# Two transformer layers on eight cores: x loaded once, head statistics on TensorE, numerators doubled, exponentials of denominators later

## The diff under test

- First P: x of each chunk is loaded once (`X0`, eight buffers a chunk) and used for squares and product. The inverse norms for the rotary part come from three matmuls per four heads (`stat4`) with two new selector matrices, and an Ln and Exp of ScalarE (`rstd4`), not by DMA. Queries are stored as 128 rows at a time. Ones are written into the value buffers chunk by chunk. The list's order of items is new (`FIRST`), its durations are new.
- Both P: the rotation's matmul takes a bank of the six for projections instead of bank 7. In the second, the rotary sum of keys is VectorE's instead of GpSimd's.
- First A: the exponential of a denominator comes two units after its logarithm, except in chunks 1 and 4; the 'W' jobs are laid out anew over the chunks.
- Second A: numerators of differential attention are doubled and copied one unit after the last value matmul, ahead of other work of VectorE; logarithms and exponentials are two units apart; the 'S' job comes 21 units after a stream instead of 10; its squares are VectorE's instead of GpSimd's; 'W' jobs come before 'O' jobs in a chunk; the first four queries are loaded in P.
- Casts of the second layer's weights: 24 in the first F, the others 2 in 11 units from unit 24, instead of 3 in 7 from unit 51.

```diff
-    SLOTS = [dict(z=5, st=2, pm=1, SQ=3, R=3, STG=3, zn=1, t=1, x=3), dict(z=5, st=2, pm=1, SQ=3, R=3, STG=3, zn=3, t=2, x=4)]
+    SLOTS = [dict(z=6, st=2, SQ=3, R=3, STG=5, zn=1, t=1, x=3), dict(z=6, st=2, SQ=3, R=3, STG=3, zn=3, t=2, x=4)]
...
-                        self.node('pool' if l else 'dve', 'rope', k, g if l else v, [('t1', k), ('t2', k)])
+                        self.node('dve', 'rope', k, v + N * 0.001, [('t1', k), ('t2', k)])
...
-                    fixed[self.last[s] + LA + 10] = ('S', ci, h)
+                    fixed[self.last[s] + LA + (10 if (ci, h) == (3, 3) else 21)] = ('S', ci, h)
...
-        WGRP = [range(0, 12), range(12, 18), (), range(18, 24)] if l == 0 else [range(24, 33), range(33, 36), range(36, 40), ()]
+        WGRP = [range(0, 4), range(4, 14), range(14, 16), range(16, 24)] if l == 0 else [range(24, 33), range(33, 36), range(36, 40), ()]
...
+            if l == 1:
+                seq.sort(key=lambda j: j[0] == 'O')
...
             if kind == 'B' or (kind == 'A' and h % 2 == 1):
-                self.fin2.setdefault(g + 2, []).append(s)
+                late = 0 if ci in (1, 4) or g + 4 >= self.G else 2
+                self.fexp.setdefault(g + late, []).append(s)
+                self.fin2.setdefault(g + 2 + late, []).append(s)
...
             if kind == 'D':
-                self.dln.setdefault(g + 2, []).append(s)
-                self.drb.setdefault(g + 3, []).append(s)
-                self.dcm.setdefault(g + 7, []).append(s)
-                self.dsq.setdefault(g + 8, []).append(s)
+                self.finn.setdefault(g - 1, []).append(s)
+                for i in range(2):
+                    self.dln.setdefault(g + 2 + i * step, []).append((s, i))
+                self.drb.setdefault(g + 3 + step, []).append(s)
+                self.dcm.setdefault(g + (15 if step else 7), []).append(s)
+                self.dsq.setdefault(g + (16 if step else 8), []).append(s)
+                x = self.jlast['S', ci, h] + 1
+                self.sex.setdefault(x + step, []).append((ci, h))
+                self.smx.setdefault(x + 2 * step, []).append((ci, h))
...
+            def stat4(ci, nm, g):
...
+                e.matmul(o, MAT['four0'], sq[P.sq[parts[0]]][:, 0:N], start=True, stop=False)
+                e.matmul(o, MAT['four1'], sq[P.sq[parts[1]]][:, 0:N], start=False, stop=False)
+                if base == 'uk':
+                    ins = e.matmul(o, MAT['quart'], sqkr[:, 0:N], start=False, stop=True)
+                else:
+                    ins = e.matmul(o, MAT['blk32'], sqr[g][:, 0:N], start=False, stop=True)
+                up(ins, b, k)
...
             for g in range(A.END):
+                for j in A.done_at.get(g, []):
+                    evict(j)
+                for s in A.finn.get(g, []):
...
+                    for b in (0, 1):
+                        e.tensor_copy(numD[h % 2][b][:, :], pb[4 + b][:, :]).then_inc(ACN.h, ACN.up((l, s, 4 + b)))
...
-                for q in range(2):
-                    o = 64 * (j % 2) + 32 * q
-                    e.dma_start(out=r4[g][o:o + 32, 0:N], in_=R[l][P.r[k]][64 * q:64 * q + 32, 0:N]).then_inc(R4[j].h, R4[j].up(k))
...
-                if (g % 8 == 3 if l == 0 else g % 7 in (1, 3, 5) and g > 50) and issued < 66:
+                if (g % 8 == 3 if l == 0 else g % 11 in (2, 8) and g >= 24) and issued < 66:
```

More of the change, by code:

```diff
@@ L104, in proj_items @@
     if l == 0:
[L105 to L111, removed]
+        return [(x[:-1], int(x[-1])) for x in (FIRST if lat else FIRST_CTX)]
     out = [('gq', j) for j in range(4)] + [('gk', 0)] if lat else [('gk', 0)]
@@ L159, in __init__ @@
         ropes = {}
-        for what, k in self.seq['pool' if l else 'dve']:
+        for what, k in self.seq['pool'] + self.seq['dve']:
             if what == 'rope':
-                ropes[k[1]] = k
+                ropes.setdefault(k[1], {})[k[2] in ('gk', 'dk')] = k
         self.rlast = ropes
@@ L171, in graph @@
         lat = 0.15
+        if l == 0:
+            for b in range(1, 4):
+                self.node('dma', 'win', b, 9.0)
         for ci in range(5):
             N = CH[ci][1]
-            mm, a, v, g = N * 0.00046, 0.18 + N * 0.00083, 0.17 + N * 0.00106, 0.2 + N * 0.002
+            mm, a, v, g = N * 0.000475, 0.18 + N * 0.00083, 0.2 + N * 0.00107, 0.2 + N * 0.00205
             nk0, nk = ('P', l, ci), ('P', l, ci + 1)
@@ L204, in graph @@
                     else:
-                        needs = [('xh', (nk0, i)) for i in range(8)] if ci else []
+                        needs = [('xh', (nk0, i)) for i in range(8)] if ci else [('win', {'nq': 1, 'nk': 2, 'nv': 3}.get(nm, 0))]
                     end = 'v' if nm in ('nv', 'uv', 'gv', 'dv') else 'cp' if nm in ('kr', 'uqr') else 'fin'
@@ L309, in order @@
                     late = [r for r in ready if r[0] <= t0 + 0.1]
-                    small = [r for r in late if r[2][0] in ('st', 'pm', 'xst')]
+                    small = [r for r in late if r[2][0] in ('st', 'pm', 'xst', 'st4')]
                     r = min(small or late, key=lambda r: r[1])
@@ L321, in order @@
                 held[take][i] = x
-                own[take][x[1]] = base.get(take, 0) + i
+                (self.turn if x[0] == 'pm' else own[take])[x[1]] = bank[take][i] if take in bank else i
                 if take == 'x':
@@ L495, in __init__ @@
                 at = max(at, lo + i * (u1 - lo) // len(seq))
+                if l == 1 and j[0] == 'O':
+                    at = max(at, u0 + LA + 22)
                 while any(at - 2 < y < at + span + 2 for y in fixed):
@@ L680, in program @@
     zn = ring(114, 3, 1024)
-    XN = {('P', 0): ring(161, 3, 2048, F32)}
     XNO = ring(193, 4, 2048, F32)
-    X0 = ring(63, 8, 2048, F32)
+    X0 = [ring(63, 8, 2048, F32)] + [ring(36 + 6 * c, 3, CH[c][1] * 4, F32) + ring(81 + 6 * c, 3, CH[c][1] * 4, F32) + ring(161, 2, CH[c][1] * 4, F32) for c in range(1, 5)]
     HB0 = [cut(mem(145, 8192), 8), cut(mem(153, 8192), 8)]
@@ L749, in program @@
     RO = sig('ro')
-    STG = [sig(f'stg{i}', 16) for i in range(3)]
-    R4 = [sig(f'r4_{i}', 16) for i in range(4)]
+    STG = [sig(f'stg{i}', 16) for i in range(5)]
+    RS4 = sig('rs4')
     XNL = [sig(f'xnl{i}', 16) for i in range(4)]
@@ L839, in program @@
     NX = {}
[L840 to L843, removed]
     nx_prev = {}
     seen = {}
[L846 to L849, removed]
+    for nk in NORMS:
+        if nk[:2] != ('P', 0):
+            for ph in ('q', 'h'):
+                for k in range(8):
+                    z = len(NX) % 4
+                    NX[nk, ph, k], nx_prev[nk, ph, k], seen[z] = z, seen.get(z), (nk, ph, k)
     HLAST = {}
@@ L1016, in proj, with latent @@
                           'gq': j * 128, 'gk': 512, 'gv': 640, 'dq': 768 + j * 128, 'dk': 1280 + j * 128, 'dv': 1792}[nm]
+                def latent(x, i, w):
+                    need(w, 0)
+                    free(e, P.z[l, ci, x, i], (l, ci, x, i))
                 fill(b, k)
@@ L1051, in stat @@
                 N = CH[ci][1]
-                e.wait_ge(SQS.h, SQS[k])
+                other = {'cq': ('cq', 0), 'uk': ('kr', 0), 'uqn': ('uqr', j // 2)}.get(nm)
+                e.wait_ge(SQS.h, max(SQS[k], SQS[l, ci, *other]) if other else SQS[k])
                 fill(b, k)
@@ L1075, in perm @@
                 free(e, P.z[k], k)
-                fill(7, k)
+                b, key = P.turn[k], ('pm', *k)
+                fill(b, key)
                 src = krr if nm == 'kr' else zr[j] if nm == 'uqr' else zn[P.pm_i[k]]
-                ins = e.matmul(pb[7][:, 0:N], MAT['perm32' if l == 0 else 'perm64'], src[:, 0:N], start=True, stop=True)
-                up(ins, 7, k)
+                ins = e.matmul(pb[b][:, 0:N], MAT['perm32' if l == 0 else 'perm64'], src[:, 0:N], start=True, stop=True)
+                up(ins, b, key)
             for what, k in P.seq['pe']:
@@ L1085, in proj_stage @@
                     stat(*k[1:])
+                elif what == 'st4':
+                    stat4(*k[1:])
                 elif what == 'pm':
@@ L1351, in proj_stage @@
                     rstd(*k[1:])
+                elif what == 'rs4':
+                    rstd4(*k[1:])
                 elif what == 'v':
@@ L1440, in att_stage @@
+                for s, part in A.dln.get(g, []):
+                    ci, h = A.streams[s][1:]
+                    if part == 0:
+                        e.wait_ge(ACN.h, ACN[l, s, 6])
+                        e.activation(denD[:, :], denD[:, :], AF.Ln).then_inc(DEX.h, DEX.up((ci, h, 0)))
+                    else:
+                        e.wait_ge(DEX.h, DEX[ci, h, 0])
+                        e.activation(denD[:, :], denD[:, :], AF.Exp, scale=-1.0).then_inc(DEX.h, DEX.up((ci, h, 1)))
                 for j in A.done_at.get(g, []):
@@ L1646, in att_stage @@
             for g in range(A.END):
+                for j in A.done_at.get(g, []):
+                    evict(j)
+                for s in A.finn.get(g, []):
```

(56 more changed lines are left out.)

390 lines of the change are left out of this document (202 added, 188 removed).

## What the kernel has to compute

```python
def modulate(x, g, shift, scale):
    return rms_norm(x, g) * (1 + scale) + shift
...
    # layer 0: latent attention; keys and queries are normalised over 64 + 32 columns of each head
    q = rms_norm((rms_norm(cq, qa_g) @ w_uq).reshape(b, t, MLA_HEADS, MLA_QK), qn_g)
    q = jnp.concatenate([q[..., :MLA_NOPE], rope_2d(q[..., MLA_NOPE:], rows, cols)], axis=-1)
    k = rms_norm(jnp.concatenate([kv[..., :MLA_NOPE], k_rope], axis=-1), kn_g)
...
def diff_attend(q, k, v, lam, scale):      # layer 1
    s = jnp.einsum('bqhcd,bkhcd->bhcqk', q, k).astype(jnp.float32) * scale
    p = jax.nn.softmax(s, axis=-1)
    w = (p[:, :, 0] - lam * p[:, :, 1]).astype(v.dtype)
    return jnp.einsum('bhqk,bkhe->bqhe', w, v)
...
    o_d = rms_norm(o_d, p['diff_subln_g']) * (1 - lam_init)
...
    x = x + g1 * o
    x = x + g2 * swiglu(modulate(x, p['norm2_g'], sh2, sc2), p['ffn_w_gate'], p['ffn_w_up'], p['ffn_w_down'])
```

## The kernel as it stood

| what | us |
|---|---|
| median of 3 runs | 2691.23 (2686.52 to 2779.06) |
| profiled execution | 2702.51, span 2701.0 |
| PE busy | 2322.9 (86%) |
| ACT busy | 1324.1 (49%) |
| DVE busy | 935.7 (35%) |
| POOL busy | 539.7 (20%) |
| start | 0 to 75 |
| P, layer 0 | 75 to 338 |
| A, layer 0 | 338 to 909 |
| F, layer 0 | 909 to 1402 |
| P, layer 1 | 1402 to 1622 |
| A, layer 1 | 1622 to 2221 |
| F, layer 1 | 2221 to 2701 |

### Profiler output for the unedited kernel

How to read it: one execution, slowest core, us unless ns; L and a number is a source line. 1 busy time by engine, 2 the same in 40 slices (tenths; PEclk the granted TensorE clock), 3 DMA queues, 4 the chain that set the end, 5 groups by cost and what they waited for, 6 DMA issues and landing times.

```text
span 2701.0 us, 39821 instructions; the slowest of 8 cores (2677.8 to 2701.0 us)
## 1 busy us (share of the span) xinstructions
PE 2322.9 (86%) x11872; PEld 977.1 (36%) x11872; DVE 935.7 (35%) x1586; ACT 1324.1 (49%) x1829; POOL 539.7 (20%) x553
## 2 busy tenths in 40 slices
PE   0788677888988999999997888778888879999999
PEld 0233322333433444444483442222222224444444
DVE  1666523233324222323235651222323442323221
ACT  0556587888979111111115767667777751121110
POOL 4344121110020001010016991222201001010000
PEclk9989898999989999999999998889999989999999
DMA  8777499769275844434264424999723455213111
GB/s 145 159 162 150 94 154 130 124 121 144 82 130 140 267 142 82 105 56 106 51 175 126 118 67 70 119 132 144 109 65 118 139 164 170 90 36 109 52 44 55
DMA packets 314349, 313.68 MB, mean 116 GB/s; under 512 B 131936, under 2 KB 215008, under 8 KB 313440
## 3 DMA queue, kind: packets, MB, share of 16 engines
q1 hardware_dynamic: 150400, 234.78, 30.2%
q0 software_dynamic: 163744, 76.35, 25.0%
HBM read 321.97 MB, written 88.08 MB: 152 GB/s over the span
## 4 chain that ended last, share of the span: by engine, by line
PE 64%; ACT 9%; issue 9%; DMA 7%; DVE 5%; POOL 3%; SPq 3%; ACTq 0%; DVEq 0%; POOLq 0%; PEldq 0%; PEld 0%
PE ps L1260 24%; PE ps L1274 11%; PE ps L1156 9%; ACT arena L1385 5%; PE ps L1184 4%; PE ps L1043 4%; PE ps L1115 4%; PE ps L1119 3%; DMA arena<-arena 2%; DMA arena<-l_ada_w 2%; PE ps L1167 2%; PE ps L1025 1%; ACT arena L1389 1%; POOL arena L936 1%; PE ps L1117 1%
## 5 line engine op out<-in xcount | busy, mean ns | idle before, releaser
L1385 ACT ACTIVATE arena<-ps 128x1024 bf16<-128x1024 f32 (+2 forms) x784 | 753.1, 999 | 233.0 <-PE ps L1119 115.8
L1260 PE MATMUL ps<-arena 128*128 128x512 bf16 (+1 forms) x3168 | 647.8, 367 | 1.2 <-DMA arena<-wg_s 1.2
L1156 PE MATMUL ps<-arena 128*128 128x512 bf16 (+6 forms) x1712 | 472.4, 378 | 35.1 <-DVE arena L1694 21.9
L1260 PEld LDWEIGHTS ps<-arena 128*128 128x128 bf16 x3168 | 309.9, 98 | 337.9 <-issue 1.7
L1463 ACT ACTIVATE arena<-ps 128x512 bf16<-128x512 f32 (+1 forms) x198 | 113.5, 573 | 498.5 <-PE ps L1260 498.3
L1274 PE MATMUL ps<-arena 128*128 128x512 bf16 (+1 forms) x1584 | 324.7, 367 | 6.9 <-DVE arena L1738 5.7
L1738 DVE TENSOR_TENSOR arena<-ps,arena 128x512 bf16<-128x512 f32 (+1 forms) x198 | 131.1, 662 | 500.5 <-PE ps L1260 474.7
L888 POOL TENSOR_TENSOR arena<-arena 128x512 bf16<-128x512 f32 (+1 forms) x112 | 111.9, 1004 | 958.6 <-PE ps L1260 439.6
L1043 PE MATMUL ps<-arena 128*128 128x512 bf16 (+1 forms) x936 | 219.7, 384 | 26.4 <-DVE arena L1773 10.5
L1115 PE MATMUL ps<-arena 96*128 96x512 bf16 (+1 forms) x592 | 188.9, 403 | 55.2 <-ACT arena L1385 39.0
L1156 PEld LDWEIGHTS ps<-arena 128*128 128x128 bf16 x1712 | 149.8, 100 | 209.6 <-issue 111.3
(11 more groups left out here) (127 smaller groups left out, 2093.3 us busy)
## 6 DMA issues: line engine op xcount, KB each, us to landing
arena<-xs SPq DMA_DIRECT2D x288, 256.0 KB, 3.5
arena<-l_ada_w POOLq DMA_DIRECT2D x48, 512.0 KB, 10.5
xs<-arena SPq DMA_DIRECT2D x96, 256.0 KB, 2.9
arena<-xT SPq DMA_DIRECT2D x88, 256.0 KB, 4.7
wg_s<-l_ffn_w_gate POOLq DMA_DIRECT2D x44, 256.0 KB, 11.0
wu_s<-l_ffn_w_up POOLq DMA_DIRECT2D x44, 256.0 KB, 10.9
wd_s<-l_ffn_w_down POOLq DMA_DIRECT2D x44, 256.0 KB, 10.3
arena<-wg_s SPq DMA_DIRECT2D x44, 256.0 KB, 7.4
```

What stands on the lines that cost most here:

```text
L1156: ins = e.matmul(pb[bb][:, c0:c1], v, p_, start=begin, stop=fin, skip_group_check=True)
L1260: ins = e.matmul(pb[b][:, 0:N], w[:, f, c * 128:(c + 1) * 128], h[:, c, 0:N], start=(c == 0), stop=(c == 7))
L1385: e.activation(dst, src, AF.Exp, scale=SC[kind]).then_inc(FREE_A[b0].h, FREE_A[b0].up((l, 'u', g)))
```

## On the chip

The edit saved 6.4% of the run time.

The kernel after took 2517.6 us, 0.9358 of the kernel before (95% interval 0.9331 to 0.9386), some 173 us less. Two of its four runs (2711 and 2734 us) fell in a state with a lower clock on a whole die, which occurs whatever the kernel; all comparisons leave such runs out.

The account below looks back on a forecast made before the run. TensorE sets the pace in the four projection and attention stages, so its idle time and a little clock can be won. Terms 45 + 25 + 5 + 5 = 80 gave 2611 us, taken as 2620 for overlap, range 2575 to 2670.

Parts of the forecast that it names:

- the second attention's term: Second attention: of 61.5 us TensorE waits for squares and bank-freeing copies, 45 expected off the path.
- a little clock: Four projection and attention stages: besides idle time, a little clock can be won, granted at 0.92 to 0.96 there.
- The exponentials limit the rest: Second attention: exponentials, 430 us busy of 599, limit what remains of the 61.5 us beyond the expected 45.
- The first attention, 5 us expected: First attention: exponentials two units later and jobs spread, together worth 5 us.
- The start and first projection, 25 us expected: First projection: of 62 us idle some 35 go, 13 come back, 20 net; 5 more from clock or start.
- A shorter start: Before the first projection: a better clock or a shorter start gives 5 us more.
- the 60 new matmuls of the statistics: First projection: three matmuls for each of 20 tiles replace the DMA broadcast, some 60 at 0.22 us, 13 us of TensorE.
- The second projection, 5 us expected: Second projection: ropes of keys move from GpSimd to VectorE and a sixth bank helps, 5 us.
- The way to a slower kernel: Both attentions: loaded VectorE delays masks and bank releases, 30 us lost; statistics add 13; about 2735 us; slower, chance 0.05.

## Afterwards

### Why the prediction was right in direction and wrong in size

The prediction was 2620 us with a range of 2575 to 2670; the kernel took 2517.6. It called faster by over 2% with 0.68, and the sign was right in every stage, but no term was large enough: 45, 25, 5 and 5 us for the second attention, the start with the first projection, the second projection and the first attention, against 88, 48, 11 and 33.

**The main cause.** It is the distance between dependent steps in the second attention, the largest single part of the gain. With these distances alone put back the kernel took 2588.6 instead of 2517.6 us; with the plan of that stage alone moved to the kernel before it took 0.9794 of its time, 53 to 55 us less. The steps are a broadcast of reciprocals by DMA, VectorE's product with them, the squares, and TensorE's sum of the squares. Counted in units (one is 1024 columns of scores) from the end of a stream, they came at 3, 7, 8 and 10 before and come at 5, 15, 16 and 21 after. Before, the broadcast landed in 2.4 us at the median and in 9.3 at the slowest, VectorE waited 43.2 us in all for it, GpSimd for VectorE, and TensorE 28.2 us for GpSimd, up to 7.5 us at a time. After, VectorE waits 6.2 us for the broadcasts, and the sum waits 9.8 us, once, for the one head whose distance stayed short.

The other parts, each put back alone: the dense casts of weights cost 27 us, VectorE's old order within a unit 25, a drain of GpSimd at the start 14, the old plan of the first attention 14. With the 71 us of the distances this makes 151 of the 173 us. The first projection proper and the second projection were not tried.

**The step that failed: the second attention's term, 45 us expected, 88 measured.** The prediction took three waits of TensorE there, 28.2 us for the squares and 21.9 and 11.4 us for copies that free its banks, and expected 45 of these 61.5 us to go. That the wait for the squares goes with a later sum was right. The size was wrong in four points.
- It priced the waits and not the slow stretches behind them. After one stall of 6.1 us the granted clock was 0.54 for 9 us, and a pair of scores took 0.61 instead of 0.39 us. Over the stage TensorE was busy 493.2 us before and 467.7 after (core 7 in both profiles, which keeps all its records) with the same matmuls: 25 us that no list of waits contains. The prediction counted "a little clock" as something to win and gave it nothing in this stage.
- It had no term for the logarithms and exponentials that now stand two units apart. Put back into one unit alone they cost 15.4 us in this stage. TensorE's scores waited 35.5 us for exponentials before and 8.4 after; with only these put back they waited 27.9, so most of that wait belongs to them and not to the stalls.
- It gave the thinner casts no price of their own. Put back alone they cost 25.2 us in this stage, where modulation weights then landed in 14.8 instead of 8.7 us.
- Against this, it priced the waits for copies, 33.3 us, too high. Two kernels with the same distances and the same casts, one with early copies and one whose TensorE waits 17.9 us for late ones, took 540.9 and 550.7 us in this stage, and they differ in more than the copies. So this error ran the other way and hid part of the others.

**"The exponentials limit the rest"** fell: ScalarE was busy 420 of 517 us and the stage still shrank.

**The first attention, 5 us expected, 33 measured.** The prediction priced the later exponentials and the spread jobs at 5; put back together they cost 13.5 us. It passed over the order of VectorE's work within a unit, which the diff shows too: copies and evictions ahead of masks. That order put back cost 21.3 us here and nothing in the second attention (2.2 us less).

**The start and first projection, 25 us expected, 48 measured.** "A shorter start" was a remark that shared 5 us with the clock; it was 24 us. The kernel before drained GpSimd behind its writing of ones, and the 35 us in which the chain of waits shows only "issue" there were not followed up. With a drain alone put back the first product came 17.7 us later, and GpSimd went on 0.6 us after the last load that it had issued had landed. The projection itself became 24 us shorter, nearly the 25 us of the whole term, so what the term missed is the start. No part of the projection was tried alone. On core 7 TensorE's idle time fell there from 66 to 36 us, by 30 where 35 was expected, and its busy time rose by 1 us where 13 was expected for the 60 new matmuls of the statistics, while the clock rose from 0.91 to 0.96. GpSimd's two kinds of waits for x, 35.8 and 15.9 us, became one of 19.2.

**The second projection, 5 us expected, 11 measured,** was not tried alone. On core 7 the clock rose from 0.94 to 0.98 there, and 7 of the 12 us are matmuls that run faster; GpSimd's busy time fell from 169 of 198 us to 144 of 186.

**The way to a slower kernel** was that VectorE, with squares, copies and ropes, delays masks and banks. Its busy time in the second attention rose only from 187.5 to 192.3 us (core 7), and with the squares back on GpSimd the kernel took the same time (stage 516.7 against 515.7 us). More work on an engine that is 37% busy did no harm; its order did good in the first attention.

### What to carry to other kernels

In a program whose engines run their instructions in a fixed order, look for chains that cross engines, and count how many units of other work lie between each step and the next; a DMA in the chain needs room for its slowest landing (9.3 us here), not its median (2.4). Price a stall of TensorE at its own length plus the slow stretch behind it. Do not add up waits as if each were time: here 17.9 us of short waits for copies were worth at most some 10. Within a unit put first what frees a bank, and last what waits for something recent. And treat a drain of GpSimd with loads of its own under way as a wait for them until a trace shows otherwise; other engines' drains were not tried.

### What was not expected of the hardware

- A drain of GpSimd held the engine from 8.3 to 47.8 us while loads that it had issued were in flight, the last of which landed at 47.2, with no work of its own ahead; in the kernel before from 15.3 to 50.6 us, with the last landing at 49.9. The profile calls this time "issue", with no releaser.
- After a stall of 6.1 us TensorE's granted clock was 0.54 for a stretch of 9 us in which it was busy 8.62 us, and then 1.00.
- With the bulk casts dense again, 512 KB loads issued by GpSimd, as the casts are, landed in 14.8 instead of 8.7 us, and 128 KB broadcasts issued by SP in 3.8 instead of 2.7 us; but the kernel before had dense casts too, and its broadcasts landed in 2.4 us.
